# Neighbourhood attention in steps of two tiles, queries and keys turned in small pieces, mask loaded during the projection

**Profile.** How to read it: one execution, slowest core, us unless ns; L and a number is a source line. 1 busy time by engine, 2 the same in 40 slices (tenths; PEclk the granted TensorE clock), 3 DMA queues, 4 the chain that set the end, 5 groups by cost and what they waited for, 6 DMA issues and landing times.

```text
span 2372.1 us, 29997 instructions
## 1 busy us (share of the span) xinstructions
PE 2221.6 (94%) x12282; PEld 1940.1 (82%) x12282; DVE 1720.6 (73%) x1362; ACT 1425.9 (60%) x1320; POOL 271.4 (11%) x193
## 2 busy tenths in 40 slices
PE   7899578999899199999999999999999999999998
PEld 7899577999887188888888888888888888888886
DVE  4523355565543688888888888888888888888886
ACT  5222366454532177677677776777767767767674
POOL 1834230000000300000000000000000000000000
PEclk9999899999999599999999999999999999999999
DMA  5130422000132779999999999999999999999993
GB/s 159 42 104 10 123 51 81 1 1 1 44 116 71 310 270 400 353 388 368 351 406 352 365 385 353 406 357 347 405 351 386 367 353 406 353 352 398 354 391 112
DMA packets 183008, 619.34 MB, mean 261 GB/s; under 512 B 47320, under 2 KB 62808, under 8 KB 182744
## 3 DMA queue, kind: packets, MB, share of 16 engines
q1 hardware_dynamic: 178264, 600.64, 66.4%
q0 software_dynamic: 4608, 16.78, 2.7%
HBM read 598.51 MB, written 24.04 MB: 262 GB/s over the span
## 4 chain that ended last, share of the span: by engine, by line
PE 61%; DVE 4%; ACT 2%; DMA 0%; issue 0%; POOL 0%; ACTq 0%; DVEq 0%; POOLq 0%
PE e_acc L1439 59%; DVE e_wl L1359 2%; ACT e_wh L1288 2%; PE e_turn L1400 2%; PE e_turn L1393 1%; DVE e_idxs L1311 1%; DVE e_vals L1310 0%; DVE squares L1312 0%; DMA squares<-hn,e_idx 0%; PE e_turn L1379 0%; POOL out L1253 0%; DVE squares L1350 0%; DVE e_xl L1330 0%; ACT e_xh L1301 0%; DVE squares L1323 0%
## 5 line engine op out<-in xcount | busy, mean ns | idle before, releaser
L1359 DVE TENSOR_TENSOR e_wl<-e_raw,e_wh 128x2816 fp32r<-128x2816 f32 (+1 forms) x429 | 1179.8, 2763 | 215.8 <-ACT e_wh L1288 212.0
L1288 ACT CAST e_wh<-e_raw 128x2816 fp32r<-128x2816 f32 (+1 forms) x432 | 990.8, 2298 | 301.9 <-PE e_acc L1439 290.7
L1439 PE MATMUL e_acc<-e_wh,e_xh 128*128 128x512 f32 (+1 forms) x1536 | 417.9, 380 | 8.7 <-DVE e_wl L1359 7.3
L1439 PE MATMUL e_acc<-e_wl,e_xh 128*128 128x512 f32 (+1 forms) x1536 | 412.9, 377 | 0.0
L1439 PE MATMUL e_acc<-e_wh,e_xl 128*128 128x512 f32 (+1 forms) x1536 | 410.3, 376 | 0.0
L1439 PEld LDWEIGHTS e_acc<-e_wh,e_xh 128*128 128x128 f32 x1536 | 274.9, 188 | 61.8 <-issue 13.2
L1439 PEld LDWEIGHTS e_acc<-e_wh,e_xl 128*128 128x128 f32 x1536 | 284.1, 188 | 47.3
L1439 PEld LDWEIGHTS e_acc<-e_wl,e_xh 128*128 128x128 f32 x1536 | 282.1, 188 | 44.1
L1439 PE MATMUL e_acc<-e_wh,e_hh 128*128 128x512 f32 x704 | 224.6, 400 | 2.2
L1439 PE MATMUL e_acc<-e_wl,e_hh 128*128 128x512 f32 x704 | 218.2, 391 | 0.0
L1439 PE MATMUL e_acc<-e_wh,e_hl 128*128 128x512 f32 x704 | 217.7, 391 | 0.0
(11 more groups left out here) (152 smaller groups left out, 2422.1 us busy)
## 6 DMA issues: line engine op xcount, KB each, us to landing
e_raw<-in_w_gate SPq DMA_DIRECT2D x128, 1408.0 KB, 9.8
e_raw<-in_w_up SPq DMA_DIRECT2D x128, 1408.0 KB, 11.4
e_raw<-in_w_down SPq DMA_DIRECT2D x176, 1024.0 KB, 6.4
p_w<-in_w_in SPq DMA_DIRECT2D x9, 1024.0 KB, 5.4
p_x<-in_x SPq DMA_DIRECT2D x8, 512.0 KB
vp<-vn SPq DMA_DIRECT2D x8, 512.0 KB, 5.9
a_vh<-vp SPq DMA_DIRECT2D x8, 512.0 KB, 4.7
m_wo<-in_w_out SPq DMA_DIRECT2D x8, 512.0 KB, 6.4
```

What stands on the lines that cost most here:

```text
L1288: nc.scalar.copy(slot(wh[m % SPLIT], n_of(m)), slot(raw[m % RING], n_of(m))).then_inc(hi_ok, 1)
L1359: nc.vector.tensor_tensor(slot(wl[m % SPLIT], n_of(m)), slot(raw[m % RING], n_of(m)), slot(wh[m % SPLIT], n_of(m)).bitcast(F32), ALU.subtr ...
L1439: ins = nc.tensor.matmul(a[:, c, 0:cw], x[:, kt, :], w[m % SPLIT][:, base + c0:base + c0 + cw], start=(start and s == 0), stop=(stop and s ...
```

**Starting point.**

| | us |
|---|---|
| time, median of 3 runs | 2396.34 |
| lowest, highest | 2374.16, 2399.4 |
| the profiled execution, its own time | 2373.89 |
| its span in the profile | 2372.1 |
| TensorE busy in the span | 2221.6 (94%) |
| VectorE busy | 1720.6 (73%) |
| ScalarE busy | 1425.9 (60%) |
| GpSimd busy | 271.4 (11%) |

**Task.**

```python
u = rms_norm(x, norm1_g)
qa, ka, va, qb, kb, vb = split(u @ w_in)            # 8 neighbourhood heads, 8 grouped heads with 2 kv heads
qa, ka, qb, kb = (rms_norm of each head); qb, kb = apply_rope(qb), apply_rope(kb)
# neighbourhood: tokens are a 16 x 64 grid, each query sees a clamped 8 x 16 window
out_a = softmax(qa @ ka_window.T / 8 + rpb[window offset]) @ va_window
# grouped: every query sees all 1024 keys
out_b = softmax(qb @ kb.T / 8) @ vb
x = x + concat(rms_norm(out_a, na_out_g), rms_norm(out_b, gqa_out_g)) @ w_out
# each of the 16 experts takes its top 128 tokens of softmax(rms_norm(x) @ w_router)
x = x + sum over experts of gate * (silu(h @ w_gate) * (h @ w_up)) @ w_down
```

**Modification.** Neighbourhood heads advance by two tiles a step, one in each bank of the score buffer and of the turned probabilities; grouped heads by one tile as before. ScalarE copies the first bank of turned probabilities out and VectorE the second, in both kinds. The two output banks become one, and the bank set free takes the turned queries and keys, which come in pieces of 512 tokens up to the third head and for grouped heads, and of 256 otherwise. GpSimd makes the second copy of the keys in place of VectorE. The mask and the position rows of the first two heads are loaded during the projection, after the rotary positions are done, into memory that held its input tiles and rotary tables; the zero fill of that buffer moves from VectorE to GpSimd. The bias is signalled by variant in place of by head. Removed lines of the attention, shown in full above, are cut.

```diff
+def load_raw(sp, d, raw, raw_in, h):
+    for r in range(BR):
+        lo, hi = max(0, r - 3), min(15, 11 + r) + 1
+        t = d["rows"]
+        src = bass.AP(t.tensor, t.offset + (h * 15 + lo + 3 - r) * GRID_W * PAD_W + 47,
+                      [[PAD_W - 1, BC], [GRID_W * PAD_W, hi - lo], [1, 48]])
+        sp.dma_start(raw[r * BC:(r + 1) * BC, h % 2, lo:hi, :], src).then_inc(raw_in[h % 2], 16)
...
+            sp.wait_ge(rope_done, 1)
+            sp.dma_start(keep["mask"], d["mask"]).then_inc(keep["mask_in"], 16)
+            sp.wait_ge(rows_out, 16 * NH)
+            for h in range(2):
+                load_raw(sp, d, keep["raw"], keep["raw_in"], h)
...
+                if n == 2:
+                    nc.gpsimd.memset(keep["raw"], 0.0).then_inc(rope_done, 1)
...
+def pieces_of(j):
+    if j < NH:
+        size = 4 if j < 3 else 2
+        return [("qk", t, size) for t in range(0, NT, size)]
+    if j % 4:
+        return [("q", t, 4) for t in (0, 4)]
+    return [(what, t, 4) for t in (0, 4) for what in ("k", "q")]
+def first_step(j):
+    return 4 * j if j <= NH else 4 * NH + NT * (j - NH)
+STEPS = [(j, s) for j in range(2 * NH) for s in range(4 if j < NH else NT)]
...
+def slots_of(j):
+    if j < 3:
+        return ((-1, -1), (0, 1), (2, 3))[j]
+    if j <= NH:
+        f = first_step(j - 2)
+        return (f + 1, f + 2, f + 3, f + 4)
+    f = first_step(j - 1)
+    return (f, f + 1, f + 2, f + 3) if j % 4 == 0 else (f, f + 2)
...
-        negs = sb("a_negs", [P, 2, KW])
+        negs = sb("a_negs", [P, 2, 2, KW])
...
-        opsum = [ps(f"a_o{b}", [P, NT, HD]) for b in range(2)]
...
+        opsum = ps("a_o", [P, NT, HD])
+        lpsum = ps("a_l", [P, 512])
...
+            def double(n, m, j, what, t, size, masks):
+                if "k" not in what:
+                    return
+                pool.wait_ge(bias_ok, masks)
+                pool.wait_ge(hi_ok, n + 1)
+                k = k1[keys_of(j)]
+                if what == "k":
+                    c = slice(t * P, (t + size) * P)
+                    ins = nc.gpsimd.tensor_copy(k[HD:P, c], k[0:HD, c])
+                else:
+                    ins = nc.gpsimd.tensor_copy(by_rows(k[0:HD, :], t, size), by_rows(k[HD:P, :], t, size))
+                ins.then_inc(dup_ok, 1)
+                pool.wait_ge(dup_ok, m)
+            pool.wait_ge(keep["mask_in"], 16)
+            pool.wait_ge(raw_in[0], 16 * BR)
+            for v in range(2):
+                masks = add_mask(0, v)
+            for piece in PIECES[-1]:
+                double(*piece, masks)
+            for v in range(2, NVAR):
+                masks = add_mask(0, v)
+            for g, (j, s) in enumerate(STEPS):
+                for piece in PIECES.get(g, []):
+                    double(*piece, masks)
+                h = j + 1
+                if h < NH and s < 3:
+                    if s == 0:
+                        pool.wait_ge(raw_in[h % 2], 16 * BR * (h // 2 + 1))
+                        wait(pool, maxed, NT * (h - 1))
+                    add_mask(h, 2 * s)
+                    masks = add_mask(h, 2 * s + 1)
...
+            def score(g):
+                j, s = STEPS[g]
+                if s == 0:
+                    pe.wait_ge(qk_split, SPLIT_BY[j + 1])
+                    pe.wait_ge(dup_ok, KEYED_BY[j + 1])
+                wait(pe, exped if g - 2 >= 4 * NH else maxed, units(g - 1) if g >= 2 else 0)
+                for i, t in enumerate(tiles(g)):
+                    q = slice(t * P, (t + 1) * P)
+                    rb, cb = place(t)
+                    for half in range(2 if j >= NH else 1):
+                        if j >= NH:
+                            out = spsum[g % 2][:, half, :]
+                            keys = lambda k: k[keys_of(j)][:, half * 512:(half + 1) * 512]
+                        else:
+                            out = spsum[g % 2][:, i, 0:KW].rearrange("p (r c) -> p r c", c=KC)
+                            keys = lambda k: k[j % 2][:].rearrange("p (r c) -> p r c", c=GRID_W)[:, 4 * rb:4 * rb + KR, KSTART[cb]:KSTART[cb] + KC]
+                        nc.tensor.matmul(out, q1[j % 2][:, q], keys(k1), start=True, stop=False)
+                        ins = nc.tensor.matmul(out, q1[j % 2][:, q], keys(k2), start=False, stop=True)
+                    ins.then_inc(scored, 1)
+            def turn_probs(g):
+                j = STEPS[g][0]
+                for bank in range(2):
+                    if j < NH or bank == 0:
+                        pe.wait_ge(exped, units(g) + bank + 1)
+                    wait(pe, free[bank], g)
+                    n, w = (3, KW) if j < NH else (4, 512)
+                    for c in range(n):
+                        ins = nc.tensor.transpose(turn[bank][:, c * P:(c + 1) * P],
+                                                  prob[:, g % 2, bank * w + c * P:bank * w + (c + 1) * P], ident[:])
+                    ins.then_inc(full[bank], 1)
+            def weigh(g):
+                j = STEPS[g][0]
+                if j < NH and STEPS[g][1] == 0:
+                    pe.wait_ge(v_in[j % 2], 16 * (j // 2 + 1))
+                if STEPS[g][1] == 0:
+                    wait(pe, o_free, j)
+                for bank in range(2):
+                    pe.wait_ge(free[bank], g + 1)
+                    if j < NH:
+                        t = tiles(g)[bank]
+                        rb, cb = place(t)
+                        for c in range(3):
+                            ins = nc.tensor.matmul(opsum[:, t, :], probT[g % 2][:, bank * 512 + c * P:bank * 512 + (c + 1) * P],
+                                                   vh[j % 2][:, cb, rb + c, :], start=(c == 0), stop=(c == 2))
                     else:
...
+                        t, = tiles(g)
+                        v = GV0 + (j - NH) // 4 * HD
+                        for c in range(4 * bank, 4 * bank + 4):
+                            ins = nc.tensor.matmul(opsum[:, t, :], probT[g % 2][:, c * P:(c + 1) * P], proj[:, c, v:v + HD],
+                                                   start=(c == 0), stop=(c == 7))
+                ins.then_inc(weighed, 1)
+            for piece in PIECES[-1]:
+                load(*piece)
             pe.wait_ge(k2_zero, 1)
...
+            score(0)
+            score(1)
+            for g in range(NSTEP):
+                turn_probs(g)
+                if g + 2 < NSTEP:
+                    score(g + 2)
+                for piece in PIECES.get(g, []):
+                    load(*piece)
+                if g:
+                    weigh(g - 1)
+            weigh(NSTEP - 1)
...
+            def exponent(g):
+                j = STEPS[g][0]
+                wait(act, full[1], g - 1)
+                for i, t in enumerate(tiles(g)):
+                    act.wait_ge(maxed, units(g) + i + 1)
+                    if j < NH:
+                        ins = nc.scalar.activation(prob[:, g % 2, i * KW:(i + 1) * KW], negs[:, g % 2, i, :], ACT.Exp,
+                                                   bias=negm[:, j % 2, t:t + 1], scale=-1.0, accum_out=rsum[:, j % 2, t:t + 1])
+                    else:
+                        ins = nc.scalar.activation(prob[:, g % 2, :].rearrange("p (h c) -> p h c", h=2), spsum[g % 2][:], ACT.Exp,
+                                                   bias=negm[:, j % 2, t:t + 1], accum_out=rsum[:, j % 2, t:t + 1])
+                    ins.then_inc(exped, 1)
+            for piece in PIECES[-1]:
+                split_hi(*piece)
+            exponent(0)
+            for g in range(NSTEP):
+                if g + 1 < NSTEP:
+                    exponent(g + 1)
+                act.wait_ge(full[0], g + 1)
+                wait(act, weighed, g - 1)
+                w = KW if STEPS[g][0] < NH else 512
+                nc.scalar.copy(probT[g % 2][:, 0:w], turn[0][:, 0:w]).then_inc(free[0], 1)
+                for piece in PIECES.get(g, []):
+                    split_hi(*piece)
...
+            def maxima(g):
+                j = STEPS[g][0]
+                for i, t in enumerate(tiles(g)):
+                    dve.wait_ge(scored, units(g) + i + 1)
+                    m = negm[:, j % 2, t:t + 1]
+                    if j >= NH:
+                        nc.vector.tensor_reduce(m, spsum[g % 2][:].rearrange("p h c -> p (h c)"), AX, ALU.max, negate=True).then_inc(maxed, 1)
+                        continue
+                    if i == 0 and g >= 2:
+                        dve.wait_ge(exped, units(g - 1))
+                    dve.wait_ge(bias_ok, NVAR * j + variant(t) + 1)
+                    nc.vector.tensor_tensor_reduce(out=negs[:, g % 2, i, :], in0=spsum[g % 2][:, i, 0:KW], in1=bias[:, j % 2, variant(t), :],
+                                                   scale=-1.0, scalar=3.0e38, op0=ALU.add, op1=ALU.min, accum_out=m).then_inc(maxed, 1)
+            def evict(g):
+                j = STEPS[g][0]
+                if g + 1 < NSTEP and STEPS[g + 1][0] == j:
                     return
...
```

(181 more changed lines are left out.)

97 lines of the change are left out of this document (19 added, 78 removed).

**After the run.** Change in run time: -2.5%.

The kernel after takes 2326.98 us, median of 4 runs between 2325.57 and 2327.26. The kernel before took 2397.87 us beside it, median of 4 runs between 2374.16 and 2400.85. The ratio is 0.9747, 95% interval 0.97 to 0.9794: the kernel is faster by 2.5%. The two executions that the traces hold differ less, 2373.89 against 2326.76 us and spans of 2372.1 against 2324.9, so what the traces can account for is 47.2 us.

What follows compares the result with a forecast made beforehand. The prediction took a loop of dependent operations, with no engine full, to bound neighbourhood heads. Heads -26, start -10 and single output bank +3 us summed to -33 us from 2396; it forecast 2360 us, range 2334 to 2381.

Steps and rivals of the forecast that it cites:

- The loop of dependent operations bounds a head; a step of two tiles pays it once for two: Neighbourhood heads: scores, maximum, exponential, turn and copy out set the pace; two-tile steps save 8 x 3.3 = 26 us.
- A step takes 3.2 to 3.3 us: Neighbourhood heads: time forecast for one two-tile step, making a head 13 us in place of 16.3.
- The margin of 0.4 to 0.5 us above the fullest engine: Neighbourhood heads: step put at 3.2 to 3.3 us, over VectorE's estimated 2.8 us of work a step.
- At most 12 us a head: Neighbourhood heads: TensorE's share was put at no more than 12 us a head, latency counted in it.
- A head takes 16.3 us: Neighbourhood heads before the change: head time read from the same piece of two successive heads, at 273.55 and 289.88 us.
- About 10 us at the start: Start of attention: loading mask and rows during projection removes VectorE's 9.9 us wait for GpSimd's bias, gaining about 10 us.
- The grouped heads gain nothing, may lose 3 us to the single bank: Grouped heads: TensorE is full with the same work, so no gain; the single output bank may cost 3 us.
- The feared hold-up at head starts: Starts of 16 heads: GpSimd's key copies or single bank cost 3 us each, giving 2434 us; slower had chance 0.06.

**Why the prediction was right in direction and too small in size.**

It forecast 2360 us, from a sum of 33 us under a kernel before of 2396, which makes 2363, and a little for its faster runs; the kernel came to 2327.0, under the low end of 2334 by 7. Faster by over 1% had a chance of 0.72, and it was.

**The main cause is that the pieces of the next head's queries and keys no longer hold up the pipeline. The new way of turning them and the two-tile steps both do this, and how they share the gain depends on the order in which they are put in.** In the kernel before, two pieces of 512 tokens a head went through ScalarE and then through VectorE, in order, ahead of the next exponential and the next maximum. With those pieces left out of six heads and nothing else changed (these heads then work on the queries and keys of the first two), a head fell from 16.34 to 11.68 us and the program by 31 us. With the new way of turning alone, at one tile a step, seven heads took 96.4 us for 118.25, of which 2.9 are dips of the clock; two-tile steps brought them to 83.2. In this order 21.9 of the 35.0 us belong to the turning and 13.2 to the steps. In the other order, with VectorE still copying the keys, seven heads took 117.9 us at one tile a step and 87.8 at two, 30.1 less (an estimated 19 at an even clock), and the copy's move to GpSimd gave 4.6. Two-tile steps with everything of the old turning were not run.

**"The loop of dependent operations bounds a head; a step of two tiles pays it once for two": the wrong mechanism.** It gave all 26 us of the heads to the two-tile step, as a loop paid once for two tiles. The loop with one tile a step ran at 11.68 us with TensorE busy 11.18, once the pieces were out of its way. VectorE's own timeline of the kernel before had shown it: ahead of a piece at 289.88 us, which the prediction quoted for the time of a head, stand 1.80 us idle for ScalarE, and behind it the next maximum. What two tiles do, as the times suggest, is give the queues slack, so that a piece is hidden: with them pieces of 512 tokens cost no more than of 256 (11.53 against 11.79 us), without them they cost 0.9 us a head more (14.54 against 13.62).

**"A step takes 3.2 to 3.3 us": mis-sized.** It measured 2.95, 11.79 us a head against the 13 forecast; the seven heads gained 35.0 us where eight had been given 26. The sum of VectorE's work had been put at 2.8 us a step, and it was busy 2.7 (10.73 a head). The margin of 0.4 to 0.5 us above the fullest engine was not needed: with scores two steps ahead TensorE was busy 11.78 of 11.79 us. "At most 12 us a head" for TensorE was the better forecast of the head, and it was in the prediction.

**"A head takes 16.3 us": the average was 16.9.** Two of seven took 17.80, in each of which the clock granted was 0.90. TensorE had been busy 1.08 and then 1.10 us of 2 before it fell to 0.50. That is 2.9 us in the seven heads of the traced execution, and none in the kernel after, whose clock is 1.00 from 270 us to the end of attention.

**"About 10 us at the start": right.** The first head ended 10.5 us earlier. With the mask and rows loaded late again and all else as after, the first maximum had its wait of 9.85 us back and the kernel took 2333.9 us, 6.9 more; so about 7 to 9 of the 10.5 are the early load. In that kernel the late mask also held up the keys, since GpSimd copies them behind its first two biases and TensorE's first scores waited 12.73 us for the copy, so what the late mask alone cost the kernel before was not measured. During projection the transfers cost nothing: from 161 to 188 us they ran beside a full TensorE, and from the issue of the last projection weights to the last of their matmuls both kernels took 86.7 us (159.91 to 246.64, and 161.29 to 248.02).

**"The grouped heads gain nothing, may lose 3 us to the single bank": the right cause, a small error.** They took 229.3 us for 232.0, a gain of 2.7, of which 1.8 are in the last head. The feared hold-up at head starts, 3 us in each of 16, isn't there: the score matmuls waited 4.9 us in all for keys, in two waits, 4.0 of them the one at the very start, where the kernel before waited 6.8.

**GpSimd's key copy is worth as much as the early mask.** Put back on VectorE in the kernel after, it brought VectorE to 11.99 us of a head of 12.48 and the kernel to 2334.1 us, 7.2 more. The prediction counted it as work that leaves and gave it no price.

**The clock, and what stays open.** The ratio of 0.9747 is about 60 us, the traces 47. The runs of the kernel before spread from 2373 to 2401 us, those of the kernel after over 1.7 us. The granted clock accounts for that spread. For 22 executions of the kernel before its mean over the program is known: it goes from 0.975 at 2372.79 us to 0.962 at 2399.85, about 2 us for each 0.001, and none lies more than 2.6 us off that line. An estimate from the trace comes to the same. A head of 17.80 us at 0.90 spent 3.56 us at half clock and took 1.46 us more than one at 1.00, 0.41 us for each; the slowest of these executions was 182 us at half clock and the fastest 119, which makes 26 us, and 27.1 were measured. In which stages the clock fell more often in the longer runs, and why, stays open, as none of them was traced.

A variant of the kernel before whose turn of the pieces stood ahead of the values' product shows the same exchange. Its clock fell in six of seven heads, 0.81 to 0.90, and those seven took 126.3 us for 118.25. At a like clock its heads were about 0.5 us shorter (17.35 us for 17.80 at 0.90, 16.22 for 16.72 at 1.00), and its ten runs lie 2.5 to 6.4 us, 4.6 on average, under the line of the kernel before. As they came, the runs were at 0.9978 of the kernel before (0.9952 to 1.0004), no difference shown.

**What to carry to other kernels.**

When two engines work on in-order queues in a software pipeline, look for what is interleaved with the pipeline before blaming its depth: time the period with the extra work left out. Count such work with the wait ahead of it, as it stands between an engine and its next pipelined operation: 4.3 us here for 1.85 us of VectorE's operations at their usual length. With the interleaved work hidden, the fullest engine was the right forecast here, 11.8 us a head, and taking 1.26 us of copies a head off the next fullest engine gave 0.7 to 1.0 us a head. Where two parts of a change remove the same stall, undo each of them alone: their shares depend on the order. And compare runs at a like clock before calling a change worthless.

**What the runs showed of the hardware.**

The clock fell in a loop broken by short waits: in the head of this fall the longest wait of TensorE's matmuls was 1.39 us. The four windows around it, in the kernel before, are:

```profile
326.00:328.00 2.00, 1.55 (x14) 1.34 (x12) 0.16 (x3) 1.96 (x6) 0.00 (x0) 1.00 0.02 4
328.00:330.00 2.00, 1.08 (x10) 0.97 (x9) 1.94 (x4) 1.11 (x3) 0.00 (x0) 1.00 0.00 0
330.00:332.00 2.00, 1.10 (x9) 0.99 (x9) 0.89 (x4) 1.55 (x5) 0.96 (x1) 0.88 0.04 8
332.00:334.00 2.00, 2.00 (x11) 2.00 (x10) 0.57 (x2) 0.79 (x4) 2.00 (x4) 0.50 0.00 0
```

TensorE goes from 2.4 to 1.2 GHz there. Its busy figure rises to 2.00 after the fall because the same matmuls take longer (98 of them were 12.37 us busy in a head at 1.00 and 13.84 in one at 0.90), so a busier TensorE at a low clock is no gain. A dip cost 1.46 us a head. Of five like heads two had such a dip and three kept 1.00. The page "TensorE: Matmul & The Clock Gate" of the Trainium skill, section "What's actually happening", says that a hardware block sets the clock by how busy the array has been recently; the rows agree, as the falls come after stretches with idle time, and the kernel after (11.79 us a head), the same with pieces of 512 tokens (11.53) and the two with the new turning at one tile a step (13.62 and 14.54, TensorE busy 12.33 and 12.27) kept 1.00 from 270 to 360 us.

VectorE's key copy took 0.42 us in 15 of 16 cases and 1.01 us in the one that met GpSimd at its bias addition (GpSimd 288.45 to 294.42 us, the copy at 290.64). In the variant with the turn moved it took 1.24 us at 291.72, inside GpSimd's 290.72 to 296.71. The page "SBUF — State Buffer" of the Trainium skill, section "Who interferes with whom", says that VectorE's copies and casts can take the pair of ports that GpSimd needs, and that whichever comes second waits; both cases agree. They do not make it a fixed price: with the copies of 256 tokens back on VectorE in the kernel after, eleven stood inside GpSimd's bias additions, and three of those took 0.70 to 0.90 us while eight took 0.29 to 0.36, against 0.29 elsewhere. On GpSimd the same copy took 0.39 us for 256 tokens, beside a VectorE busy 10.73 of 11.79 us.
